# Reordering weight loads, layer-norm work and embedding sums in a two-layer hybrid encoder trunk

## The edit

Four parts. (1) In the mixer, GpSimd's queue waits for all matmuls up to the layer norm's sums before it reloads the two GLU slots. (2) The embedding stage's sums of squares are taken two blocks behind instead of one, with three buffers, at another place of the arena. (3) All four VectorE parts of the layer norm are issued before the ScalarE parts, of which two come before the first block of branch A and two behind it. (4) For the first mixer pass the loads of constants, x and the weights of f, q and og are reordered; those weights come in pieces of one head (128 columns), and the gates of the first pass are computed head by head, with v for all heads behind the second head.

```diff
+        def load_piece(nm, hd):
+            st = slots[sidx[nm]]
+            b = {"f": 1, "q": 0, "v": 2, "og": 3}[nm]
+            c0, n = (b * 512, 512) if nm == "v" else (b * 512 + hd * 128, 128)
+            o0 = 0 if nm == "v" else hd * 128
+            t = pcs[nm, hd] = Tl(None, "piece_%s%d" % (nm, hd))
+            P.dma("pool", lambda e: e.dma_start(out=st.ap.rearrange("p (k n) -> p k n", k=8)[:, :, o0:o0 + n],
+                                                in_=w_in[0, :, c0:c0 + n].rearrange("(k p) n -> p k n", p=128)), out_t=t)
+        def landed(t):
+            return {t.dsem: t.dcnt}
         load_x(0, 0)
+        P._wait("pool", landed(xt[3][0][0]))
+        for nm in ("f", "q", "og"):
+            load_piece(nm, 0)
+        P._wait("sp", landed(pcs["q", 0]))
         load_x(0, 1)
-        w_emit_upto(3)
+        P._wait("pool", landed(xt[4][0][1]))
+        for nm in ("f", "q", "og"):
+            load_piece(nm, 1)
+        load_piece("v", 0)
...
+        for hd in (2, 3):
+            for nm in ("f", "q", "og"):
+                load_piece(nm, hd)
...
             def step(self, oc):
-                if oc > 0:
+                if oc >= self.lag:
                     self.sums()
                 self.square(oc)
             def finish(self):
-                self.sums()
-                rs = AR(self.base + 4096, 4096, F32, "ars")
+                while self.n < 8:
+                    self.sums()
+                rs = AR(self.base + 2048 * (self.lag + 1), 4096, F32, "ars")
...
+        def start_norm(t_):
+            b = ps()
+            for kc in range(8):
+                q_, xk = st_sq[kc % 4], xt[kc][0][t_]
+                if kc % 2 == 0:
+                    act(q_, q_.ap, xk, xk.ap, AF.Square)
+                else:
+                    tt(q_, q_.ap, xk, xk.ap, xk, xk.ap, ALU.mult)
+                mm(b, b.ap, ones, ones.ap, q_, q_.ap, kc == 0, kc == 7, True)
+            r_ = st_rs[t_]
+            act(r_, r_.ap, b, b.ap, AF.Ln, bias=EPS, scale=1.0 / D)
+            act(r_, r_.ap, r_, r_.ap, AF.Exp, scale=-0.5)
+            for kc in range(8):
+                stt(h[kc][t_], h[kc][t_].ap, xt[kc][0][t_], xt[kc][0][t_].ap, cv[0].ap[:, C_GMIX + kc:C_GMIX + kc + 1],
+                    r_, r_.ap, ALU.mult, ALU.mult, rd=[cv[0]])
...
+            if early:                                  # l == 0 and hf == 0
+                for hd in range(3):
+                    for t_ in range(2):
+                        gate_ev(hd, t_, gate_mm(hd, t_, "f"), gate_mm(hd, t_, "q"), None, gate_mm(hd, t_, "og"))
+                        if hd == 0 and t_ == 0:
+                            start_norm(1)
+                    both((hd, 0), (hd, 1))
+                    if hd == 1:
+                        for j in range(8):
+                            pv = gate_mm(j % 4, j // 4, "v")
+                            cp(Vtok[j], Vtok[j].ap, pv, pv.ap)
+                closing((3, 0), (3, 1), ("f", "q", "og"))
...
                     yield
+                P._wait("pool", {"pe": P.cnt["pe"]})
                 wrel(W["glub"])
                 wrel(W["glua"])
...
-            ln_apply(0)
-            ln_apply(1)
+            for cc in range(4):
+                ln_dve(cc)
+            ln_act(0)
+            ln_act(1)
             branch_a(0, 0)
-            ln_apply(2)
-            ln_apply(3)
+            ln_act(2)
+            ln_act(3)
             to_channels()
...
-            acc = Acc(hf, l == n_layers - 1 and hf == 1)
+            acc = Acc(hf, l == n_layers - 1 and hf == 1, 32768, 2)
...
-        for _ in norm_steps(0, 0, C_GMIX, h, False):
-            pass
-        P._wait("sp", {"act": P.cnt["act"]})
+        start_norm(0)
+        P._wait("sp", landed(pcs["og", 3]))
         load_x(1, 0)
         load_x(1, 1)
```

More of the change, by code:

```diff
@@ L419, in build_nc @@
                     plans[(l, stage, hf)] = plan_pass(l, [stage])
[L421 to L425, removed]
+        P.dma("sp", lambda e: e.dma_start(out=cv[0].ap, in_=cvec_d[0, :, :]), out_t=cv[0])
         def load_x(hf, t_):
@@ L430, in load_x @@
                       out_t=xt[kc][hf][t_])
+        pcs = {}
+        sidx = {"f": 0, "q": 1, "v": 2, "og": 3}
+        def load_piece(nm, hd):
[8 more added lines that the diff above has]
+            return {t.dsem: t.dcnt}
         load_x(0, 0)
+        P._wait("pool", landed(xt[3][0][0]))
+        for nm in ("f", "q", "og"):
+            load_piece(nm, 0)
+        P._wait("sp", landed(pcs["q", 0]))
         load_x(0, 1)
-        w_emit_upto(3)
+        P.dma("sp", lambda e: e.dma_start(out=smask.ap, in_=const_d[:, 256:768]), out_t=smask)
+        P._wait("pool", landed(xt[4][0][1]))
+        for nm in ("f", "q", "og"):
+            load_piece(nm, 1)
+        load_piece("v", 0)
+        P.dma("pool", lambda e: e.dma_start(out=ident.ap, in_=const_d[:, 0:128]), out_t=ident)
+        for hd in (2, 3):
+            for nm in ("f", "q", "og"):
+                load_piece(nm, hd)
+        P.dma("sp", lambda e: e.dma_start(out=mask.ap, in_=const_d[:, 128:256]), out_t=mask)
+        P.dma("sp", lambda e: e.dma_start(out=cv[1].ap, in_=cvec_d[1, :, :]), out_t=cv[1])
+        wstate["emitted"] = 4
         mset(ones, ones.ap, 1.0)
@@ L506, in build_nc, with __init__ @@
         class Acc:
-            def __init__(self, hf, keep=False, base=NSCR):
-                self.hf, self.keep, self.base = hf, keep, base
-                self.sq = [AR(base + i * 2048, 2048, BF16, "asq%d" % i) for i in range(2)]
+            def __init__(self, hf, keep=False, base=NSCR, lag=1):
+                self.hf, self.keep, self.base, self.lag = hf, keep, base, lag
+                self.sq = [AR(base + i * 2048, 2048, BF16, "asq%d" % i) for i in range(lag + 1)]
                 self.b = bank2[3]
@@ L514, in square @@
                 xk = xs[oc][self.hf]
-                act(self.sq[oc % 2], self.sq[oc % 2].ap, xk, xk.ap, AF.Square)
+                act(self.sq[oc % (self.lag + 1)], self.sq[oc % (self.lag + 1)].ap, xk, xk.ap, AF.Square)
             def sums(self):
@@ L521, in sums @@
                     sl = slice(t_ * 512, (t_ + 1) * 512)
-                    mm(self.b, self.b.ap[:, sl], ones, ones.ap, self.sq[oc % 2], self.sq[oc % 2].ap[:, sl], oc == 0, oc == 7, t_ == 1)
+                    mm(self.b, self.b.ap[:, sl], ones, ones.ap, self.sq[oc % (self.lag + 1)], self.sq[oc % (self.lag + 1)].ap[:, sl], oc == 0, oc == 7, t_ == 1)
             def step(self, oc):
-                if oc > 0:
+                if oc >= self.lag:
                     self.sums()
@@ L555, in scale_steps @@
                 yield
+        st_sq = [AR(8192 + i * 1024, 1024, BF16, "ssq%d" % i) for i in range(4)]
+        st_rs = [AR(12288 + i * 2048, 2048, F32, "srs%d" % i) for i in range(2)]
+        def start_norm(t_):
[13 more added lines that the diff above has]
+                    r_, r_.ap, ALU.mult, ALU.mult, rd=[cv[0]])
         def weave(main, side):
@@ L588, in mixer @@
             wvv, wgv = kview(wv, 8, 512), kview(wg, 8, 512)
+            early = l == 0 and hf == 0
             def gate_mm(hd, t_, which):
@@ L592, in gate_mm @@
                 p_ = ps()
+                w_, wv_ = {"f": (wf, wfv), "q": (wq, wqv), "og": (wg, wgv), "v": (wv, wvv)}[which]
+                if early:
+                    w_ = Bank(None, (w_, pcs[which, 0 if which == "v" else hd]))
                 for kc in range(8):
@@ L595, in gate_mm @@
                     if which == "v":
-                        mm(p_, p_.ap, x_, x_.ap[:, hs], wv, wvv[:, kc, :], kc == 0, kc == 7, kc == 7)
+                        mm(p_, p_.ap, x_, x_.ap[:, hs], w_, wv_[:, kc, :], kc == 0, kc == 7, kc == 7)
                     else:
-                        w_, wv_ = {"f": (wf, wfv), "q": (wq, wqv), "og": (wg, wgv)}[which]
                         mm(p_, p_.ap, w_, wv_[:, kc, hs], x_, x_.ap, kc == 0, kc == 7, kc == 7)
                 return p_
-            first = [gate_mm(0, 0, nm) for nm in ("f", "q", "v", "og")]
-            flush()
+            if not early:
+                first = [gate_mm(0, 0, nm) for nm in ("f", "q", "v", "og")]
+                flush()
             sog = [AR(c * 1024, 1024, BF16, "sog%d" % c) for c in range(8)]
@@ L628, in gate_ev @@
                 lb_a, oml_a, lb_t = lb_ap(l, hd)
-                A, G, B, C, Fq = tmp[hd % 2]
+                A, G, B, C, Fq = tmp[t_ if early else hd % 2]
                 cs = slice(t_ * 4, (t_ + 1) * 4)
@@ L635, in gate_ev @@
                 ts(A, A.ap, A, A.ap, oml_a, lb_a, ALU.mult, ALU.add, rd=[lb_t])
-                cp(Vtok[j], Vtok[j].ap, pv, pv.ap)
+                if pv is not None:
+                    cp(Vtok[j], Vtok[j].ap, pv, pv.ap)
                 ts(G, G.ap, A, A.ap, -1.0, 1.0, ALU.mult, ALU.add)
             def gate_ph2(hd, t_):
-                A, G, B, C, Fq = tmp[hd % 2]
+                A, G, B, C, Fq = tmp[t_ if early else hd % 2]
                 cs = slice(t_ * 4, (t_ + 1) * 4)
@@ L656, in gate_ph2, with both @@
```

(34 more changed lines are left out.)

## The computation

```python
for i in range(DEPTH):                       # DEPTH = 2
    h = rmsnorm(x, g_mix[i])
    zq, zf, zi, zog, zglu, zga, zgb = split(h @ w_in[i])      # 1024 x 5120
    # mixer A: gated linear recurrence, 4 heads of 128
    log_f = log(lb + (1 - lb) * sigmoid(zf));  k = 1 - exp(log_f)
    o = hgrn2_recurrence(silu(zq), k, zi, log_f)
    o = rmsnorm(o, hg_norm_g[i]) * silu(zog)
    # mixer B: convolution of 31 taps on 512 channels
    u = zglu + b_glu[i]
    u = u[..., :512] * sigmoid(u[..., 512:])
    u = silu(layernorm(causal_dwconv(u, conv_w[i], conv_b[i]), ln_g[i], ln_b[i]))
    y = sigmoid(zga) * (o @ w_br_a[i]) + sigmoid(zgb) * (u @ w_br_b[i])
    x = x + y @ w_out[i]
    up = causal_dwconv(rmsnorm(x, g_ffn[i]) @ w_up[i], ffn_conv_w[i], ffn_conv_b[i])
    x = x + (silu(up[..., :2816]) * up[..., 2816:]) @ w_down[i]
    # per-layer input embedding
    x = x + sigmoid(rmsnorm(x, g_ple[i]) @ w_ple_gate[i]) * (p[i] @ w_ple_proj[i])
return rmsnorm(x, g_final)
```

## The kernel as it stood

| | before |
|---|---|
| median of 3 runs | 2309.59 us (2306.28 to 2311.42) |
| profiled execution, its own time | 2309.08 us |
| its span on the slowest core | 2307.5 us |
| PE (TensorE matmul) busy | 2091.4 us, 91% of the span |
| DVE (VectorE) busy | 1403.6 us, 61% |
| ACT (ScalarE) busy | 1077.6 us, 47% |
| POOL (GpSimd) busy | 170.1 us, 7% |
| chain that ended last, by engine | PE 80%, ACT 6%, DVE 6%, DMA 4%, issue 3% |
| mean granted TensorE clock, slowest core | 0.962 of full speed |

### Profiler output for the unedited kernel

How to read it: one execution, slowest core, us unless ns; L and a number is a source line. 1 busy time by engine, 2 the same in 40 slices (tenths; PEclk the granted TensorE clock), 3 DMA queues, 4 the chain that set the end, 5 groups by cost and what they waited for, 6 DMA issues and landing times.

```text
span 2307.5 us, 29242 instructions; the slowest of 8 cores (2291.8 to 2307.5 us)
## 1 busy us (share of the span) xinstructions
PE 2091.4 (91%) x10176; PEld 985.3 (43%) x10176; DVE 1403.6 (61%) x1861; ACT 1077.6 (47%) x1303; POOL 170.1 (7%) x181
## 2 busy tenths in 40 slices
PE   3986999689999999998899789987999999999985
PEld 0453444444444444443334534444444444444432
DVE  3686346553598539965657444574348862897256
ACT  2544146352477337732445532545228741875143
POOL 1021000000000100010000000000000010001000
PEclk9998999899999999999999899998999999999997
DMA  9544463633554675387355545164454365546434
GB/s 188 103 120 91 73 92 50 139 93 59 83 74 53 84 102 74 50 130 140 55 73 102 127 82 83 29 128 111 92 90 73 51 84 76 91 61 92 66 65 149
DMA packets 211495, 206.36 MB, mean 89 GB/s; under 512 B 7435, under 2 KB 186251, under 8 KB 211350
## 3 DMA queue, kind: packets, MB, share of 16 engines
q0 software_dynamic: 166160, 140.89, 42.8%
q1 hardware_dynamic: 45190, 63.59, 9.2%
HBM read 319.07 MB, written 26.26 MB: 150 GB/s over the span
## 4 chain that ended last, share of the span: by engine, by line
PE 80%; ACT 6%; DVE 6%; DMA 4%; issue 3%; SPq 1%; DVEq 0%; ACTq 0%; another core or an unknown queue 0%; POOLq 0%
PE ps L310 79%; ACT arena L319 5%; DVE arena L323 2%; ACT L319 1%; DVE arena L327 1%; DMA x_sb<-xT 1%; DMA scr_u<-arena 1%; DVE x_sb L323 1%; DMA arena<-scr_dg 1%; SPq L429 1%; DMA ws_sb<-w_in 0%; DMA scr_dg<-arena 0%; DVE arena L644 0%; PE ps L788 0%; SPq L702 0%
## 5 line engine op out<-in xcount | busy, mean ns | idle before, releaser
L310 PE MATMUL ps<-h_sb,ws_sb 128*128 128x512 bf16 x5376 | 1218.8, 385 | 40.3 <-ACT arena L319 31.0
L310 PEld LDWEIGHTS ps<-h_sb,ws_sb 128*128 128x128 bf16 x5376 | 529.2, 99 | 691.7 <-issue 86.2
L310 PE MATMUL ps<-arena,ws_sb 128*128 128x512 bf16 x2816 | 636.4, 381 | 13.8 <-ACT arena L319 10.4
L319 ACT ACTIVATE arena<-ps 128x1024 bf16<-128x1024 f32 (+3 forms) x484 | 401.4, 845 | 395.1 <-PE ps L310 376.2
L327 DVE SCALAR_TENSOR_TENSOR arena<-arena,cv_sb 128x1024 f32<-128x1024 bf16 x352 | 432.1, 1280 | 42.3 <-ACT arena L319 40.8
L310 PEld LDWEIGHTS ps<-arena,ws_sb 128*128 128x128 bf16 x2816 | 276.1, 98 | 350.3 <-issue 21.9
L319 ACT ACTIVATE arena<-x_sb 128x1024 bf16<-128x1024 f32 (+1 forms) x120 | 114.9, 970 | 499.8 <-DVE x_sb L323 365.9
L319 ACT ACTIVATE arena<-ps,cv_sb 128x1024 f32<-128x1024 f32 (+2 forms) x272 | 264.3, 973 | 144.2 <-PE ps L310 118.8
L323 DVE TENSOR_TENSOR arena<-arena 128x1024 bf16<-128x1024 f32 (+3 forms) x252 | 247.7, 1003 | 11.3 <-ACT arena L319 6.0
L319 ACT ACTIVATE arena<-arena 128x512 f32<-128x512 f32 (+3 forms) x256 | 203.5, 813 | 31.6 <-DVE arena L327 13.6
L327 DVE SCALAR_TENSOR_TENSOR arena<-arena,ps 128x1024 f32<-128x1024 f32 x64 | 77.8, 1221 | 211.3 <-PE ps L310 174.1
(11 more groups left out here) (55 smaller groups left out, 693.9 us busy)
## 6 DMA issues: line engine op xcount, KB each, us to landing
ws_sb<-w_in POOLq DMA_DIRECT2D x40, 1024.0 KB, 13.5
ws_sb<-w_up POOLq DMA_DIRECT2D x40, 1024.0 KB, 11.4
ws_sb<-w_down POOLq DMA_DIRECT2D x32, 704.0 KB, 9.2
arena<-scr_dg SPq DMA_DIRECT2D x48, 288.0 KB, 3.2
scr_dg<-arena SPq DMA_DIRECT2D x32, 288.0 KB, 5.6
x_sb<-xT SPq DMA_DIRECT2D x32, 256.0 KB, 17.3
ws_sb<-w_out POOLq DMA_DIRECT2D x8, 1024.0 KB, 11.5
ws_sb<-w_ple_gate POOLq DMA_DIRECT2D x8, 1024.0 KB, 11.5
```

The lines of the kernel that those rows point to most:

```text
L310: P.op("pe", lambda e: e.matmul(out_ap, l_ap, r_ap, start=start, stop=stop), reads=[l_t, r_t], writes=[out_t], inc=inc)
L319: P.op("act", lambda e: e.activation(out=out_ap, in_=in_ap, func=func, **kw), reads=[in_t] + list(rd), writes=[out_t])
```

## Forecast, written ahead of the run

TensorE, busy 91% of the span, was taken to bound the kernel, so only its idle stretches could be won. The terms 14 + 22 + 8 - 6 = 38 us gave 2272 us, range 2254 to 2294.

## Measured

Faster: a run takes 2.9% less time than it did.

The changed kernel takes 2241.69 us against 2309.45 us, a ratio of 0.9709 with a 95% interval of 0.9692 to 0.9726: 67.8 us faster, where some 38 us were forecast, and below the lower end of the range, 2254 us. In the last two experiments many executions showed a lower clock on one die and ran longer; there only the others are given, without an interval.

A forecast was written before the change was run, and what follows sets the result against it.

The forecast's parts named there:

- 14 for the start: First mixer pass: less data ahead of the first gate matmuls wins 14 us net of the 25.41 us wait for x.
- 22 for the reload: Mixer's convolution: with the GLU reload past the layer norm's sums, 22 of 27.8 us of tap load waits go.
- 8 for the embedding: Embedding stage: sums two blocks behind no longer wait for the square just issued; 8 of about 20 us taken.
- less 6 for a collision: Mixer: reloaded weight blocks run beside the layer norm's output trip through scratch; 6 us charged over four passes.
- VectorE's part first only helps that trip start earlier: Layer norm: issuing VectorE's part first only starts the output's scratch trip earlier; no gain of its own counted.
- The strongest case for the other side: Reload slows both scratch trips, 58 us waited before branch B; convolution, embedding and start gains lost: 2332 us; slower 0.05.
- 17 won, 3 given back: Start: 17 of 25.41 us go; 3 come back because the last heads' pieces arrive while TensorE already wants them.

The follow-up runs named there:

- the last two experiments: Kernel before with only ScalarE's layer norm order moved: 2322.20 and 2323.48 us; the same with the second branch weight load held back: 2304.69 and 2307.01 us.
- another run: Kernel before with only the wait that holds the GLU slots' reload back until the layer norm's sums: 2286.81 us against 2311.58, ratio 0.9886.

## Afterwards

### Why the prediction was right in direction and too small

**The main cause.** The kernel became 67.8 us faster where about 38 were forecast (14 for the start, 22 for the reload, 8 for the embedding, less 6 for a collision). Two parts give most of it, and each gives it alone. With the layer norm's order alone the kernel took 2284.06 us against 2311.58 (27.5 us), because ScalarE then frees TensorE's buffers without a stop for VectorE; the forecast had nothing for this. With the reload of the two GLU weight slots held back alone it took 2286.81 (24.8 us). The new start alone gave 13.2 us and the later embedding sums alone 3.7. The four sum to 69.2 us.

**The step that failed.** The prediction said of the layer norm that "VectorE's part first only helps that trip start earlier", gave it nothing, and charged 6 us to the same stretch for weight loads beside the normalised output's trip. Measured, the branch stretches of the four passes (two layers, two halves of the positions) became 23.4 us shorter. The prediction had priced the stretch by transfers alone and never asked what ScalarE's queue did there, although TensorE waited 31.0 us for ScalarE in those four stretches before (15.3 after). Before, in the second pass, the Silu of the last two channel blocks waited 3.96 us for VectorE, whose part stood behind branch A's first product; the tanh of the next blocks of branch A, whose inputs lay ready in PSUM, the memory that TensorE writes its results to, stood behind the Silu; and TensorE waited 4.96 us for those PSUM buffers at the fourth block. After, that wait is 0.71 us. The Trainium skill, "Perfetto Trace Analysis", section "Tensor Engine Instruction (MATMUL, LD_WEIGHTS)", says that ScalarE and VectorE take their instructions strictly first in, first out; the trace agrees, the tanh starts at 506.10 us, right behind the Silu.

**The clock adds to it.** After the 4.96 us wait 16 matmuls took 6.05 us instead of 3.61, at a granted clock of 0.58 in that stretch, most of it the lower of the two levels (1.2 and 2.4 GHz); after the 0.71 us wait they took 3.61. So this pass lost 4.96 + 2.44 us and now loses 0.71, plus 1.40 in branch B: 5.3 us, near the 5.9 per pass by stages. The 2.44 is this pass's figure: over four passes and six cores the loss behind that wait was 1.3 to 3.0 us. The prediction counted waits and no clock.

**The order does two things, and needs both.** Moving only ScalarE's Silu behind the second tanh took the wait at the fourth block away, and the kernel was 12 us slower (2322.20 against 2310.85 us): TensorE came to branch B sooner, the next weight load started ahead of the read of the normalised output, and TensorE waited 11.31 us for the read. With that load held back too, the waits were 4.2 to 6.6 us per pass and the time, 2304.69 and 2307.01 us, was level with the kernel before. With VectorE's part first, the read is asked for 19.7 us into the branch stretch (472.57 less 452.84) instead of 23.9 (508.40 less 484.47), and TensorE hardly waits for it. With the layer norm's order alone it is also 19.7 us, 4.1 earlier than with ScalarE's Silu moved and the load held back, and the wait for it in that pass is 0.59 us instead of 4.53. So "helps that trip start earlier" was true, and it was not "only": the earlier trip is what lets the freed ScalarE pay. What is shown is that the first half alone gains nothing; the earlier trip without the freed queue was not tried.

**The reload.** Right in mechanism and nearly in size: 22 us were expected of the 27.8 us that TensorE waits for the convolution's taps, and holding the reload back alone brought 24.8. With it alone the convolution's store landed in 2.01 us instead of 7.42 and the tap load behind it in 2.94 instead of 7.14; in the changed kernel the waits for taps are 4.9 us in all. The Trainium skill, "DMA: Bandwidth & Descriptors", section on queues, rings and completion order, says that each DMA engine goes round the queues that have work, packet by packet; the trace fits that in so far as the same store takes 3.7 times as long beside two weight loads; that the turns go by packets, no run here shows.

**The collision that was feared.** The strongest case for the other side had both scratch trips of the normalised output slowed in all passes and 58 us lost. The reload does run beside that trip now, but it is over (453.31 + 17.82 = 471.13 us in the second pass) when the read begins at 472.57; it is the stores before it that are slowed, to 7.0 us at most. TensorE waits 2.0 us for the trip in the whole changed kernel, and not for the reload's sake: with the layer norm's order alone, the reload as it was, it waits 3.5 us, and with the reload held back alone not at all. So nothing of the charge of 6 us shows.

**The start.** 14 us expected (17 won, 3 given back), 13.2 measured alone. That the sum fits is luck, for both terms were larger: 21 us were won by the time that the kernel before begins its gates, and about 10 given back. The prediction gave them back because the weights of the last heads would come too late. They did not: no wait for them shows. Instead TensorE stands from 26.40 to 38.51 us for the norm of the second 512 positions, which are asked for only when the first head's q weights have landed (20.87 us), then goes at VectorE's pace for eight matmuls, at a clock of 0.50 from 38.5 to 45.5 us. A wait of 3.94 us for the next weight block follows behind the gates (0.38 before).

**The embedding.** 8 us were expected, out of some 20 us of waits for the square just issued; the later sums alone gave 3.7, with an interval that still holds 8, and the passes themselves show 0.5. The waits of 10.9 us in the last stretch were two in each pass, one for the first sigmoid and one at the second block's sums, and not one at every block; only the second kind could go. And ScalarE and VectorE need 4.79 us for a block, as long as TensorE with its 22 matmuls (22 x 0.216 = 4.75), so in the first pass the wait taken from the sums (2.01 us) came back at the end of the pass (1.71 to 4.66 us).

**Left open.** The gates behind the embedding stage were 4.9 us shorter in the changed kernel's trace (61.0 to 56.1 us). They took 56.0 us with the norm order alone and 60.6 with the start alone, neither of which touches that stage, so this is not put down to any part.

### What to carry to other kernels

When TensorE waits for ScalarE, look in ScalarE's own timeline for what stands ahead of the instruction that frees the buffer: an instruction there that waits for a third engine holds up everything behind it, and putting that third engine's work first can be worth more than the work itself. Before moving an instruction to free one wait, find what the faster engine reaches next and which load its progress triggers; here freeing one half without the other lost 12 us. Price a wait with the clock it leaves behind, and hold back bulk loads that nothing needs soon while small round trips are on the path.

### What the runs showed of the hardware

A wait of 4.96 us was followed by 16 matmuls of 128x512 at 6.05 us instead of 3.61 (4.99 in another run after 4.95 us), while after waits of 1.95 and 0.71 us they ran at 3.61. Eight Silu on ScalarE that stood 3.96 us for VectorE held up two tanh whose inputs were ready. A store of 256 KB to scratch landed in 2.0 us alone and in 7.4 us beside two 1 MB weight loads. Loading weights by 128 columns instead of 512 raised the software queue's packets from 5864 to 15039 for the same 5.4 MB, and its engine time from 56.2% to 77.2% of the first 70 us: a packet took less (58 ns against 107, from share, time and count), but not in proportion to its size (357 bytes against 948). The other queue moved less beside it (4.82 MB against 8.26), so this is no price of a packet by itself.
